# A root's table, operands made block by block and idle products between two projections

**Profile.** The page is one execution under the profiler, slowest core; times in us unless marked ns, Lnnn a source line. Parts: engine busy times, 40 slices in busy tenths (PEclk is TensorE's granted clock), DMA queues, the critical chain, the costliest instruction groups (busy, mean ns, idle before and its releaser), DMA issues.

```text
span 3047.1 us, 24729 instructions
## 1 busy us (share of the span) xinstructions
PE 2106.5 (69%) x8570; PEld 1583.4 (52%) x8570; DVE 2462.3 (81%) x2627; ACT 886.3 (29%) x931; POOL 652.1 (21%) x656
## 2 busy tenths in 40 slices
PE   9999999999999999999998910004565200016562
PEld 7888888888888887788787810001122100002121
DVE  6675689999999987575565899979998899986677
ACT  5544443333333365534454411110000000000000
POOL 0000000000000000000000075863333343333332
PEclk9999999999999999999999955557767655557866
DMA  6454778898988955344354599999999999999997
GB/s 246 173 199 169 300 262 321 328 346 333 337 334 329 350 216 180 139 153 155 125 207 153 215 405 397 417 422 421 421 422 421 422 422 422 422 422 421 421 421 313
DMA packets 133191, 958.52 MB, mean 315 GB/s; under 512 B 14833, under 2 KB 15153, under 8 KB 17137
## 3 DMA queue, kind: packets, MB, share of 16 engines
q0 software_dynamic: 89824, 650.98, 52.4%
q1 hardware_dynamic: 43280, 306.44, 27.2%
q10 hardware_dynamic: 2, 0.01, 0.0%
HBM read 955.23 MB, written 2.13 MB: 314 GB/s over the span
## 4 chain that ended last, share of the span: by engine, by line
PE 56%; DMA 24%; DVE 14%; issue 3%; POOL 2%; ACT 1%; SPq 0%; DVEq 0%; POOLq 0%; ACTq 0%
DMA rows_g<-in_v_tab_dram,idx 18%; PE bank L641 17%; PE bank L645 17%; PE bank L642 17%; DVE rows_g L2620 9%; DMA rows_g<-in_u_tab_dram,idx 5%; PE bank L1165 2%; POOL rows_g L618 2%; DVE bank L2669 1%; DMA raw<-in_wstream_dram 1%; PE bank L673 1%; PE bank L994 0%; PE bank L940 0%; PE bank L681 0%; DVE WL L1774 0%
## 5 line engine op out<-in xcount | busy, mean ns | idle before, releaser
L1774 DVE TENSOR_TENSOR WL<-raw,WH 128x2048 fp32r<-128x2048 f32 x287 | 656.9, 2290 | 290.9 <-ACT WH L1179 284.9
L1165 PE MATMUL bank<-rows_g,diag 128*128 128x512 f32 x488 | 350.8, 886 | 735.4 <-DMA rows_g<-in_v_tab_dram,idx 735.4
L641 PE MATMUL bank<-WH,UH 128*128 128x512 f32 x1952 | 772.3, 396 | 5.8 <-DVE WL L1774 2.7
L645 PE MATMUL bank<-WH,UL 128*128 128x512 f32 x1952 | 762.7, 391 | 0.0
L642 PE MATMUL bank<-WL,UH 128*128 128x512 f32 x1952 | 762.4, 391 | 0.0
L1179 ACT ACTIVATE WH<-raw 128x2048 fp32r<-128x2048 f32 x287 | 549.8, 1917 | 685.9 <-DMA raw<-in_wstream_dram 672.5
L1165 PEld LDWEIGHTS bank<-rows_g,diag 128*128 128x128 f32 x488 | 134.3, 289 | 952.6 <-issue 649.5
L2620 DVE CUSTOM_DVE_ANT_0 rows_g<-rows_g,bank 128x2048 f32<-128x2048 f32 x233 | 524.5, 2285 | 35.0 <-DMA rows_g<-in_u_tab_dram,idx 34.3
L2669 DVE SCALAR_TENSOR_TENSOR bank<-rows_g,gate_w,bank 128x2048 f32<-128x2048 f32 x193 | 454.5, 2355 | 117.5 <-DMA rows_g<-in_v_tab_dram,idx 99.1
L641 PEld LDWEIGHTS bank<-WH,UH 128*128 128x128 f32 x1952 | 367.8, 188 | 83.1 <-issue 5.9
L645 PEld LDWEIGHTS bank<-WH,UL 128*128 128x128 f32 x1952 | 367.9, 188 | 77.2
(11 more groups left out here) (402 smaller groups left out, 1621.7 us busy)
## 6 DMA issues: line engine op xcount, KB each, us to landing
raw<-in_wstream_dram SPq DMA_DIRECT2D x288, 1024.0 KB, 4.8
ada_w<-in_ada_dram POOLq DMA_DIRECT2D x96, 1024.0 KB, 7.3
rows_g<-in_u_tab_dram,idx POOLq DMA_INDIRECT x256, 23.4
rows_g<-in_v_tab_dram,idx POOLq DMA_INDIRECT x256, 30.4
X<-in_x_dram SPq DMA_DIRECT2D x4, 512.0 KB, 9.8
c_row<-in_c_rows_dram POOLq DMA_DIRECT2D x1, 2048.0 KB, 8.8
ctx_x<-in_ctx_dram POOLq DMA_DIRECT2D x1, 2048.0 KB, 10.2
gb<-mod_rows POOLq DMA_DIRECT2D x2, 1024.0 KB, 5.8
```

What stands on the lines that cost most here:

```text
L641: pe.matmul(o, ah[:, k0 + k, t], wh[:, w], start=first and k == 0, stop=False)
L645: mm = pe.matmul(o, al[:, k0 + k, t], wh[:, w], start=False, stop=last and k == nk - 1)
L1165: mm = pe.matmul(bank[c], diag[:, n % 2, :], row(q)[:, c * CW:(c + 1) * CW], start=s == mine[0], stop=s == mine[-1])
L1774: dve.tensor_tensor(WL[:, n % SLOTS_W, :], raw[:, n % SLOTS_W, :], WH[:, n % SLOTS_W, :].bitcast(F32), ALU.subtract).then_inc(lo_ready, 1)
```

**Starting point.**

| what | value |
|---|---|
| median of 3 runs | 3048.84 us (3047.76 to 3050.46) |
| the profiled execution, and its span | 3049.02 us, 3047.1 us |
| busy over the span: TensorE, VectorE, ScalarE | 69%, 81%, 29% |
| mean granted TensorE clock, 1640 to 1650 us | 1.00 |
| the same, 1650 to 1655 us | 0.61 |
| the same, 1655 to 1665 us | 0.68 |
| the same, 1665 to 1740 us | 1.00 |
| DMA share and rate, 1640 to 1650 us | 0.46, 175 GB/s |
| DMA share and rate, 1780 to 1800 us | 1.01, 423 GB/s |

**Task.**

```python
x_lat = x_lat + m_lat[2] * (y_l @ w_out[l])                        # output projection
hf = modulate(rmsnorm_2(x_lat, norm_ffn[l]), m_lat[3], m_lat[4])   # root, scale, shift
...
def peer_ffn(h, wq, keys, u_tab, v_tab):
    q = (ht @ wq).astype(jnp.float32).reshape(n, PEER_HEADS, 2, PEER_DK // 2)   # query projection
    s = jnp.einsum('nhpc,pkc->nhpk', q, keys.astype(jnp.float32))
    s1, i1 = lax.top_k(s[:, :, 0], PEER_TOPK)
    ...                                      # 16 of 16384 experts for each token and head
    a = jnp.einsum('nd,nhkd->nhk', xb, jnp.take(u_tab, eb, axis=0))
    w = (gb * jax.nn.gelu(a.astype(jnp.float32))).astype(xb.dtype)
    return jnp.einsum('nhk,nhkd->nd', w, jnp.take(v_tab, eb, axis=0))
```

**Patch.** It has four parts. ScalarE runs a root on a small unused value before the last output tile's squares. Part 0 of the query operands is made one block after another: ScalarE writes UH and no longer writes the scaled value back into PSUM; VectorE makes the remainder from the PSUM block in two instructions, and TensorE waits block by block. Part 1 is transposed into the accumulator banks of the second query tile, as part 0 takes one bank for each block. TensorE runs 40 products of 128 x 256 bfloat16 values that nothing reads, ahead of the transposes.

```diff
+        rest = view("rest", "P", 10240, [CK, T])
...
+        spare = tiny("spare", [1])
...
                 for k in range(nk):
                     w = slice(k * CW, (k + 1) * CW)
+                    if each is not None:
+                        pe.wait_ge(*each(k))
...
+            SIDE = ACC[(Q_WQ + 1) % 2]
+
             def queries_turned(r):
                 pe.wait_ge(sem("xn_ready"), NB * xn_made[5] + r + 1)
+                if r == 0:
+                    for k in range(CK):
+                        for b in range(NB):
+                            mm = pe.transpose(DB[k][:, b * P:(b + 1) * P], XN2[:, b, k * P:(k + 1) * P], ident[:, :])
+                        if k % 2:
+                            mm.then_inc(sem("xn_turned"), 1)
+                    return
                 if r >= 2:
                     pe.wait_ge(sem("u_ready"), KT * 4 + CK * (r - 1))
-                turn_part(r, XN2, DB[2 * (r % 2):2 * (r % 2) + 2])
+                turn_part(r, XN2, SIDE if r == 1 else DB[2 * (r % 2):2 * (r % 2) + 2])
+
+            def stay_warm(n):
+                for _ in range(n):
+                    pe.matmul(DB[3][:, 0:NB * P], ident_b[:, :], mask_b[:, :, :].rearrange("p d t -> p (d t)"), start=True, stop=True)
...
+            stay_warm(40)
             queries_turned(0)
             queries_turned(1)
-            linear_among(S_WQ, Q_WQ, 0, OUT_TILES, queries(), ready=u_parts(4, 1))
+            linear_among(S_WQ, Q_WQ, 0, OUT_TILES, queries(), ready=u_parts(4, 1),
+                         each=lambda k: (sem("u_ready"), KT * 4 + k + 1))
...
                 for t in range(OUT_TILES):
+                    if t == OUT_TILES - 1:
+                        act.activation(spare[:, :], l_ms[0][:, 0:1], ACT.Sqrt)
                     yield from until(CPT * (t + 1) + 2)
...
             def queries_part(r):
-                turned_part(r, 4, DB[2 * (r % 2):2 * (r % 2) + 2], lambda k: sc_ffn[:, k:k + 1], lambda k: modt[:, 3 * KT + k, 0:1],
-                            S_WQ)
+                if r == 0:
+                    act.wait_ge(split_used, S_WQ)
+                    for k in range(CK):
+                        act.wait_ge(sem("xn_turned"), 8 * 4 + k // 2 + 1)
+                        act.activation(UH[:, k, :], DB[k][:, 0:T], ACT.Identity, scale=sc_ffn[:, k:k + 1],
+                                       bias=modt[:, 3 * KT + k, 0:1]).then_inc(sem("uh_ready"), 1)
+                    return
+                turned_part(r, 4, SIDE if r == 1 else DB[2 * (r % 2):2 * (r % 2) + 2], lambda k: sc_ffn[:, k:k + 1],
+                            lambda k: modt[:, 3 * KT + k, 0:1], S_WQ)
...
             def queries_part(r):
-                turned_part(r, 4, DB[2 * (r % 2):2 * (r % 2) + 2])
+                if r == 0:
+                    for k in range(CK):
+                        dve.wait_ge(sem("uh_ready"), KT * 4 + k + 1)
+                        link(dve.scalar_tensor_tensor(rest[:, k, :], DB[k][:, 0:T], sc_ffn[:, k:k + 1], UH[:, k, :].bitcast(F32),
+                                                      ALU.mult, ALU.subtract))
+                        dve.tensor_scalar(UL[:, k, :], rest[:, k, :], modt[:, 3 * KT + k, 0:1], None, ALU.add).then_inc(sem("u_ready"), 1)
+                    return
+                turned_part(r, 4, SIDE if r == 1 else DB[2 * (r % 2):2 * (r % 2) + 2])
```

More of the change, by code:

```diff
@@ L631, in _, with products @@
         def _(pe):
-            def products(n, banks, k0, nk, i, per, ah, al, blocks=NB, first=True, last=True):
+            def products(n, banks, k0, nk, i, per, ah, al, blocks=NB, first=True, last=True, each=None):
                 pe.wait_ge(lo_ready, lin(n + 1, i, per))
@@ L646, in products, with tile @@
                 mm.then_inc(split_used, 1)
-            def tile(n, q, par, i=None, per=0, qper=0, work=iter(()), ready=None):
+            def tile(n, q, par, i=None, per=0, qper=0, work=iter(()), ready=None, each=None):
                 pe.wait_ge(acc_free_act, lin(q + 1, i, qper))
@@ L651, in tile @@
                 for m in range(CPT):
-                    if ready is not None:
+                    if ready is not None and (m or each is None):
                         pe.wait_ge(*ready(m))
-                    products(n + m, ACC[par], m * CK, CK, i, per, UH, UL, first=m == 0, last=m == CPT - 1)
+                    products(n + m, ACC[par], m * CK, CK, i, per, UH, UL, first=m == 0, last=m == CPT - 1,
+                             each=None if m else each)
                     next(work, None)
@@ L658, in u_parts, with linear_among @@
                 return lambda m: (sem("u_ready"), KT * call + CK * max(m + 1, least))
-            def linear_among(n0, q0, t0, tiles, work, ready=None):
+            def linear_among(n0, q0, t0, tiles, work, ready=None, each=None):
                 for t in range(t0, tiles):
-                    tile(n0 + CPT * t, q0 + t, (q0 + t) % 2, work=work, ready=ready if t == t0 else None)
+                    tile(n0 + CPT * t, q0 + t, (q0 + t) % 2, work=work, ready=ready if t == t0 else None,
+                         each=each if t == t0 else None)
                 for _ in work:
```

**Estimate beforehand.** No engine was taken as saturated; TensorE's 12.4 us gap before the first query product was on the path. Blocks and table 3.75 us plus clock 1.5 us sum to 5.25 us, giving 3043.6 us, between 3041.0 and 3047.0 us.

**Effect.** Run time stayed within half a per cent, down by 0.17%.

| | before | after |
|---|---|---|
| median of 16 runs each | 3050.27 us | 3044.67 us |
| ratio, 95% interval | 1 | 0.9983 (0.9976 to 0.9990) |
| span of the profiled execution | 3047.1 us | 3039.6 us |

What follows compares the result with a forecast made beforehand.

Steps and rivals of the forecast that it cites:

- The pause is on the path: TensorE's 12.4 us gap, last output product to first query product: what it loses the kernel loses, nearly one for one.
- The table: Ahead of the query stage: with the 1.28 us table load made earlier, ScalarE's root starts about 0.8 us sooner.
- The blocks: First query operands: TensorE waits for one block, not four; VectorE's normalizing ends last; 3.75 us gained with the earlier table load.
- The idle products: Ahead of the transposes: they keep the clock at its upper level; 1.7 us come back, counted as 1.5 us.
- The strongest way to lose: Before the query stage: clock falls during idle products, transposes held back about 3 us, root's table loaded again; about 3051 us.

**Why the prediction was right, and where a step of it was not.**

The main cause of the measured 5.2 us is that the first part of the query operands is made block by block. With the blocks alone, without early table and idle products, the distance from the last output product to the end of the first query chunk fell from 20.01 to 15.52 us, and the kernel took 0.9987 of the time before (0.9978 to 0.9997); the whole change brings that distance to 14.62 us and the kernel to 0.9983. A gain of 5.25 us was forecast. The forecast time, 3043.6 us, is 1.1 us below the measured 3044.67 us, as it was counted from the median of three runs, 3048.84 us, where 16 runs give 3050.27 us.

- *The pause is on the path, and what it loses the kernel loses one for one.* Right. Where idle products were tripled to make it 6.61 us longer, the kernel took 7.1 us more. In eight kernels whose pause and first chunk together took from 14.62 to 21.23 us, the time from there to the copy of the third query tile was 67.24 to 67.27 us, and from that copy to the last normalization 1306.2 to 1307.5 us. So the gathers gave nothing back, as far as a spread of 1.3 us can show; the gains under 1 us named below are read in the pause and the chunk and not at the end.
- *The table: about 0.8 us.* Right: with the early table alone taken back, the pause was 0.82 us longer. The rest of the load's 1.28 us was hidden behind VectorE's sums.
- *The blocks: VectorE's normalizing is what ends last, and about 3 us are gained.* Right: the pause shrank by 3.76 us with the table, where 3.75 us were forecast, and VectorE went straight from normalizing to the first block. The two instructions of a block took 0.8 us from start to start, where a block feeds TensorE for 1.38 us, so no later block was waited for. Whether the single block or ScalarE's dropped write-back brings more was not measured apart; in the trace of the kernel with table and idle products but no blocks, the first block's remainder is there about 2.3 us before the fourth's, so by that estimate it is the single block.
- *The idle products keep the clock at its upper level, and give 1.5 us back.* This is the step that failed, and only by luck was its size nearly met: the first chunk became 1.63 us shorter, but most of that came from the blocks. Without idle products the clock fell in the pause, but rose again while transposes and products followed each other closely, and the chunk took 6.01 us with the early table and 5.59 us without it, against 7.20 us before and 5.57 us in the change. In pause and chunk together the idle products were worth 0.52 us with the early table and 0.10 us without it. Where the blocks were taken away and the idle products kept, the chunk even took 8.39 us: the clock held through the idle products and the transposes, and fell in the 3.78 us for which TensorE then waited for VectorE. Filling that wait with 30 more idle products brought the chunk to 5.55 us. What the forecast missed is the second wait: it asked what the clock does between the output products and the transposes, and not what it does between the transposes and the first product. That wait was 2.53 us before the change, and the clock fell three products behind it; the blocks shorten it to 1.28 us, and without idle products to nothing, as the transposes then run at half rate until the operands are there.
- *The strongest way to lose*, idle products that run at the lower level and hold the transposes back, did not come about: 40 of them took 4.54 us, as estimated, and the transposes began 1.0 us after their end.

The Trainium skill, "TensorE: Matmul & The Clock Gate", section "Part 1: The HAM clock gate (the "warmup" mystery)", says that the throttled state is the default and that activity releases it. The traces agree in that: eight transposes took 1.97 us behind 5.41 us of standing still, and 1.09 us behind the idle products. How much of the first chunk falls into the recovery differs from one profiled execution to the next (without idle products it took 0.44 us longer with the early table, and 0.04 us longer without it), and one profile of each does not settle whether the table has to do with that.

**What to carry to other kernels.**

When the last operand sets the start of a stage, split what the first instruction waits for, before anything else: here four blocks made one by one brought 4.5 of 5.4 us. An idle product is only as good as the next wait: if TensorE stands still again between it and the real work, the clock can fall there, as it did around a wait of 3.78 us and did not around one of 1.28 us. To see how a small change fares, count from an instruction just ahead of it to one just behind it; total times of single executions can't resolve it.

**What was not expected of the hardware.**

Idle products followed by a second wait left the chunk at 8.39 us, slower than 7.20 us with no idle products at all: before the change 7 of the chunk's 24 products lasted over 0.55 us, here 14 did. The idle products made the second wait longer themselves: at the upper clock the 16 transposes took 1.97 us instead of 3.68 us, and TensorE then stood still for 3.78 us instead of 2.53 us.

The larger part of the scatter between profiled executions lies ahead of the pause and not in the gathers. In the eight profiled executions the last output product started between 1645.6 and 1649.5 us, though nothing ahead of it differs but one small root with its table load in some of them; from the third query tile to the end, with some 500 gathers, they differ by 1.3 us.
